# Chunked first pieces, small rows on another queue, and several reordered stages in a four-part decoder trunk

**Profile.** The page is one execution under the profiler, slowest core; times in us unless marked ns, Lnnn a source line. Parts: engine busy times, 40 slices in busy tenths (PEclk is TensorE's granted clock), DMA queues, the critical chain, the costliest instruction groups (busy, mean ns, idle before and its releaser), DMA issues.

```text
span 1626.6 us, 21965 instructions
## 1 busy us (share of the span) xinstructions
PE 1589.6 (98%) x8996; PEld 1341.9 (82%) x8996; DVE 1325.0 (81%) x1188; ACT 1059.7 (65%) x955; POOL 15.7 (1%) x17
## 2 busy tenths in 40 slices
PE   7999999998999999999999999999999999999997
PEld 6988888887999877888888888888888888888885
DVE  5767666666798578889888889889889888889886
ACT  5455343437633477777777777777777777777777
POOL 0000000000100100000000000000000000000000
PEclk9999999999999999999999999999999999999999
DMA  9534555544422357999999999998999998999990
GB/s 298 194 129 162 207 182 207 181 156 130 117 93 93 110 181 272 364 381 362 366 364 330 376 373 356 360 375 325 377 373 358 360 371 316 363 387 357 361 374 33
DMA packets 220191, 450.22 MB, mean 277 GB/s; under 512 B 10270, under 2 KB 58300, under 8 KB 220092
## 3 DMA queue, kind: packets, MB, share of 16 engines
q1 hardware_dynamic: 219404, 447.78, 76.5%
q10 hardware_dynamic: 688, 1.05, 0.2%
HBM read 447.75 MB, written 1.05 MB: 276 GB/s over the span
## 4 chain that ended last, share of the span: by engine, by line
PE 85%; DVE 7%; ACT 4%; issue 2%; DMA 0%; SPq 0%; DVEq 0%; ACTq 0%
PE ps L606 23%; PE ps L608 23%; PE ps L607 23%; PE ps L794 6%; DVE w_lo L2076 3%; PE ps L796 3%; ACT w_hi L1476 2%; PE ps L1038 2%; PE ps L650 1%; DVE odd L2380 1%; ACT L1488 0%; PE ps L659 0%; PE ps L1301 0%; PE ps L1303 0%; PE ps L1335 0%
## 5 line engine op out<-in xcount | busy, mean ns | idle before, releaser
L2076 DVE TENSOR_TENSOR w_lo<-raw,w_hi 128x2048 fp32r<-128x2048 f32 x421 | 957.8, 2292 | 180.4 <-ACT w_hi L1476 180.1
L1476 ACT ACTIVATE w_hi<-raw 128x2048 fp32r<-128x2048 f32 x421 | 806.2, 1916 | 200.8 <-PE ps L608 195.7
L606 PE MATMUL ps<-w_hi,x_both 128*128 128x512 f32 x1096 | 436.5, 398 | 6.4 <-DVE x_both L2100 3.8
L608 PE MATMUL ps<-w_hi,x_both 128*128 128x512 f32 x1096 | 428.9, 391 | 0.0
L607 PE MATMUL ps<-w_lo,x_both 128*128 128x512 f32 x1096 | 428.5, 391 | 0.0
L606 PEld LDWEIGHTS ps<-w_hi,x_both 128*128 128x128 f32 x1096 | 206.8, 189 | 50.6 <-issue 5.5
L608 PEld LDWEIGHTS ps<-w_hi,x_both 128*128 128x128 f32 x1096 | 206.6, 189 | 44.4
L607 PEld LDWEIGHTS ps<-w_lo,x_both 128*128 128x128 f32 x1096 | 207.1, 189 | 40.9
L606 PE MATMUL ps<-w_hi,ff 128*128 128x512 f32 x576 | 225.5, 391 | 0.0
L608 PE MATMUL ps<-w_hi,ff 128*128 128x512 f32 x576 | 224.4, 390 | 0.0
L607 PE MATMUL ps<-w_lo,ff 128*128 128x512 f32 x576 | 224.2, 389 | 0.0
(11 more groups left out here) (348 smaller groups left out, 1253.2 us busy)
## 6 DMA issues: line engine op xcount, KB each, us to landing
raw<-in_w_moe SPq DMA_DIRECT2D x336, 1024.0 KB, 6.7
raw<-in_w_dense SPq DMA_DIRECT2D x42, 1024.0 KB, 5.0
raw<-in_w_in_odd SPq DMA_DIRECT2D x16, 1024.0 KB, 5.6
raw<-in_w_in_even SPq DMA_DIRECT2D x12, 1024.0 KB, 10.5
raw<-in_w_ple_gate SPq DMA_DIRECT2D x8, 1024.0 KB, 6.1
raw<-in_w_out_even SPq DMA_DIRECT2D x4, 1024.0 KB, 5.4
raw<-in_w_out_odd SPq DMA_DIRECT2D x4, 1024.0 KB, 4.9
raw<-in_w_ple_proj SPq DMA_DIRECT2D x2, 1024.0 KB, 5.0
```

The costliest lines, as they stand in the source:

```text
L606: pe.matmul(acc, lh, rh, start=first, stop=False)
L608: return pe.matmul(acc, ll, rh, start=False, stop=final)
L1476: act.activation(w_hi[:, n % SPLIT, :], raw[:, slot, :], ACT.Copy).then_inc(hi_rdy, 1)
L2076: dve.tensor_tensor(w_lo[:, n % SPLIT, :], raw[:, slot, :], w_hi[:, n % SPLIT, :].bitcast(F32), ALU.subtract).then_inc(lo_rdy, 1)
```

**Starting point.**

- time, median of 3: 1630.36 us
- profiled execution: own time, span: 1628.4 us, 1626.6 us
- TensorE matmul busy: 1589.6 us (98%), granted clock 0.994
- VectorE busy: 1325.0 us (81%)
- ScalarE busy: 1059.7 us (65%)
- mean DMA rate over the span: 277 GB/s
- TensorE busy in 0 to 40 us, of 40: 29.12 us, granted clock 0.91
- in 80 to 120 us, of 40: 37.12 us, 0.96
- in 360 to 400 us, of 40: 35.17 us, 1.00
- in 600 to 640 us, of 40: 36.60 us, 0.96
- in 680 to 1580 us, of 900: 899.25 us, 1.00
- in 1600 to 1627 us, of 27: 17.38 us, 0.91

**Computes.**

```python
# SEQ 256, D_MODEL 1024, D_FF 3584, 8 experts, top 2, f32 throughout
def swiglu(xn, w1, w3, w2):
    return (jax.nn.silu(xn @ w1) * (xn @ w3)) @ w2

def reference(x, p, positions, ...):
    h = x
    for i in range(2):
        j = i // 2
        hn = rmsnorm(h, ln_mix[i])
        if i % 2 == 0:
            # combined input projection; 4-head differential attention and a gated short
            # convolution, concatenated, then one output projection
            h = h + even_mixer(hn, ...)
            h = h + swiglu(rmsnorm(h, ln_ffn[i]), w1_dense[j], w3_dense[j], w2_dense[j])
        else:
            # gated DeltaNet, 8 heads, chunked delta rule
            h = h + odd_mixer(hn, ...)
            # top-2-of-8 routed swiglu; the result does not depend on the blocking
            h = h + moe_swiglu(rmsnorm(h, ln_ffn[i]), w_router[j], w1_moe[j], w3_moe[j], w2_moe[j])
        gate = jax.nn.sigmoid(rmsnorm(h, ln_ple[i]) @ w_ple_gate[i])
        h = h + gate * (p[i] @ w_ple_proj[i])
    return rmsnorm(h, ln_final)
```

**Modification.** The small rows (gains, convolution weights, the identity) are loaded from ScalarE's queue, no longer from SyncE's ahead of the first weights. The first two pieces are split by halves of 1024 columns, between the norm's chunks, and TensorE takes them by chunks of 128 rows with both token tiles. In the mixer a table load, the heads' squares and the convolution's rounding change places. At the end of the dense MLP and in the delta net's front, splits move behind additions and norms. In the routing the tokens' ranks and selection come ahead of the softmax gates, TensorE gathers tokens before the gates are there, and the overflow tables are computed in six parts, one in each of six steps. In the tail the last gate column of the second token tile is computed in two halves, into two banks; VectorE takes its squares. The diff, cut:

```diff
@@ -528,21 +530,8 @@
...
             x_v = a["x"][0].rearrange("(t p) d -> p t d", p=P)
-            rows = [
-                (rows1[0:16, :], a["ln_mix"].rearrange("i (k p) -> (i k) p", p=P)),
-                (rows1[16:32, :], a["ln_ffn"].rearrange("i (k p) -> (i k) p", p=P)),
-                (rows1[32:48, :], a["ln_ple"].rearrange("i (k p) -> (i k) p", p=P)),
-                (rows1[48:49, :], a["subln_gain"]),
-                (rows1[49:50, :], a["onorm_gain"]),
-                (rows1[50:62, :], a["conv_w_short"].rearrange("o j (m p) -> (o j m) p", p=P)),
-                (rows2[0:96, :], a["conv_w_qkv"].rearrange("o j (m p) -> (o j m) p", p=P)),
-            ]
-            assert 16 * len(rows) == ROWS_IN
             sp.dma_start(h[:, 0, :], x_v[:, 0, :]).then_inc(x_in[0], 16)
             sp.dma_start(h[:, 1, :], x_v[:, 1, :]).then_inc(x_in[1], 16)
-            sp.dma_start(con[:, 0:P], a["con"][:, 0:P]).then_inc(id_in, 16)
-            for dst, src in rows:
-                sp.dma_start(dst, src).then_inc(rows_in, 16)
             for n, src in enumerate(static):
...
@@ -679,7 +668,16 @@
...
             pe.wait_ge(st_sb, 2)
-            both_tokens_out((4, 5), P_QKV_E, norm=0)
+            for n in range(2):
+                wh, wl = split_of(n, 512)
+                for k in range(4):
+                    if k % 2 == 0:
+                        pe.wait_ge(lo_rdy if k else dve_part, n + 1)
+                    first(0, 4 * n + k)
+                    for t in range(NT):
+                        xk = tuple(v[:, 4 * n + k, t * P:(t + 1) * P] for v in (xs_hi, xs_lo))
+                        last = product(ps[:, 4 + t, :], xk, (wh[:, k, :], wl[:, k, :]), n == 0 and k == 0, n == 1 and k == 3)
+                last.then_inc(piece_used, 1)
             both_tokens_out((6, 7), P_QKV_E + 2)
...
@@ -710,10 +708,15 @@
...
+            def conv_half(k):
+
+                if k % 2 == 0:
+                    pe.wait_ge(sc_lo, (k - 4) // 2 + 1)
+
             def mix_out(j, half):
...
                 split_wait(n)
-                tokens_out((2 * j, 2 * j + 1), (xs_hi, xs_lo), n, half, opening=1)
+                tokens_out((2 * j, 2 * j + 1), (xs_hi, xs_lo), n, half, opening=1, ready_k=conv_half if half else None)
...
@@ -747,7 +750,6 @@
...
             pe.wait_ge(sm_read, 2 * HEADS_A)
-            pe.wait_ge(sc_lo, 2)
             mix_out(0, 1)
...
@@ -1292,11 +1294,13 @@
...
-            def gather(banks):
+            def gather(banks, opening=False):
...
                         for t in range(NT):
+                            if opening and q == 0 and c == 0:
+                                pe.wait_ge(half_done, 4 + t)
                             chunk = slice((2 * q + c) * P, (2 * q + c + 1) * P)
...
@@ -1337,10 +1341,10 @@
...
             pe.wait_ge(m_hlo, 2 * NT)
+            pe.wait_ge(n_lo, KC * 5)
+            gather(G_FIRST, opening=True)
             pe.wait_ge(m_sel, 1)
-            pe.wait_ge(n_lo, KC * 5)
             pe.wait_ge(pp_sb, 1)
-            gather(G_FIRST)
             slots(4)
...
@@ -1442,7 +1446,7 @@
...
                 turn_h(5, half)
-            for j, half, t in ((0, 0, 0), (0, 0, 1), (0, 1, 0), (0, 1, 1), (1, 0, 0), (1, 1, 0), (1, 0, 1), (1, 1, 1)):
+            for j, half, t in ((0, 0, 0), (0, 0, 1), (0, 1, 0), (0, 1, 1), (1, 0, 0), (1, 1, 0)):
                 i = 2 * j + half
...
@@ -1456,6 +1460,15 @@
...
                     last.then_inc(gt_ps, 1)
+            for bank, cut in zip(LAST_BANK, (slice(0, SEQ), slice(SEQ, 512))):
+                for half in range(2):
+                    wh, wl = split_of(2, 512) if half == 0 else (
+                        w.rearrange("p (k n) -> p k n", n=512) for w in (last_hi, last_lo))
+                    for k in range(4):
+                        xk = tuple(v[:, 4 * half + k, P:2 * P] for v in (xs_hi, xs_lo))
+                        last = product(ps[:, bank, cut], xk, (wh[:, k, cut], wl[:, k, cut]),
+                                       half == 0 and k == 0, half == 1 and k == 3)
+                last.then_inc(gt_ps, 1)
...
@@ -1521,11 +1534,36 @@
...
+            rows = [
+                (rows1[0:16, :], a["ln_mix"].rearrange("i (k p) -> (i k) p", p=P)),
+                (rows1[16:32, :], a["ln_ffn"].rearrange("i (k p) -> (i k) p", p=P)),
+                (rows1[32:48, :], a["ln_ple"].rearrange("i (k p) -> (i k) p", p=P)),
+                (rows1[48:49, :], a["subln_gain"]),
+                (rows1[49:50, :], a["onorm_gain"]),
+                (rows1[50:62, :], a["conv_w_short"].rearrange("o j (m p) -> (o j m) p", p=P)),
+                (rows2[0:96, :], a["conv_w_qkv"].rearrange("o j (m p) -> (o j m) p", p=P)),
+            ]
+            assert 16 * len(rows) == ROWS_IN
+            act.dma_start(con[:, 0:P], a["con"][:, 0:P]).then_inc(id_in, 16)
+            for dst, src in rows:
+                act.dma_start(dst, src).then_inc(rows_in, 16)
             act.wait_ge(eps_set, 1)
             norm_std(0, lambda t: act.wait_ge(x_in[t], 16))
-            splits(0)
+
+            def part_hi(n, part):
+
+                act.wait_ge(raw_in[RAW_SLOT[n]], 16)
+                cut = slice(part * 2 * 512, (part + 1) * 2 * 512)
+                act.activation(w_hi[:, n, cut], raw[:, RAW_SLOT[n], cut], ACT.Copy).then_inc(hi_rdy if part else act_part, 1)
+
+            part_hi(0, 0)
             act.wait_ge(st_sb, 2)
-            norm_hi(0)
+            norm_hi(0, range(0, 2))
+            part_hi(0, 1)
+            norm_hi(0, range(2, 8))
+            part_hi(1, 0)
+            part_hi(1, 1)
+            ahead[0] = 2
             splits(2)
...
@@ -1572,15 +1610,18 @@
...
                 act.wait_ge(av_ps, hd + 1)
-                act.activation(oat[:, :, hd, :], ps[:, 5, 0:SEQ].rearrange("p (t v) -> p t v", t=NT), ACT.Copy)
+                act.activation(oat[:, :, hd, :], ps[:, 5, 0:SEQ].rearrange("p (t v) -> p t v", t=NT), ACT.Copy).then_inc(o_sb, 1)
+
+            def head_squares(hd):
+                act.wait_ge(o_sb, hd + 1)
                 for t in range(NT):
                     at = t * HEADS_A + hd
-                    last = act.activation(osq[:, t, hd, :], ps[:, 5, t * P:(t + 1) * P], ACT.Square,
-                                          accum_out=oss[:, at:at + 1])
-                last.then_inc(o_sb, 1)
+                    last = act.activation(osq[:, t, hd, :], oat[:, t, hd, :], ACT.Square, accum_out=oss[:, at:at + 1])
+                return last
...
                 act.wait_ge(mix_conv, 2 * m + 2)
+                act.wait_ge(piece_used, P_CONV_E + 6)
                 act.activation(xs_hi[:, 4 + 2 * m:6 + 2 * m, :], mix_c[:, 2 * m:2 * m + 2, :], ACT.Copy).then_inc(sc_hi, 1)
...
@@ -1592,20 +1633,23 @@
...
             heads_in(0)
+            head_squares(0)
             exps(2)
...
             heads_in(1)
+            head_squares(1)
             exps(3)
...
             splits(P_OUT_E + 1)
+            sc_first(0)
             heads_in(2)
-            load_table(ACT.Sqrt)
             probs_in(3)
-            sc_first(0)
+            head_squares(2)
             sc_first(1)
             heads_in(3)
-            act.wait_ge(o_sb, HEADS_A)
+            link(head_squares(3))
+            load_table(ACT.Sqrt)
             act.activation(osd[:, 0:8], oss[:, 0:8], ACT.Sqrt, scale=1.0 / P, bias=eps5[:, 0:1]).then_inc(o_sd, 1)
...
@@ -1678,8 +1722,8 @@
...
                 squared(3, t, 0, H_AT[3][0] - 1 + t)
+            splits(P_GATE_E + 5)
             norm_hi(3, range(0, 4))
-            splits(P_GATE_E + 5)
             act.wait_ge(gate_ps, 2)
...
@@ -1889,7 +1933,12 @@
...
             small_out(1, 2 * NE, 0)
+            def proj_out(j, t):
+                act.activation(pp[:, t, j * 512:(j + 1) * 512], ps[:, 4 + 2 * j + t, :], ACT.Copy).then_inc(pp_sb, 1)
+
             load_table(ACT.Exp)
+            act.wait_ge(gt_ps, 1)
+            proj_out(0, 0)
             act.wait_ge(lg_max, 1)
...
@@ -1897,11 +1946,6 @@
...
-            def proj_out(j, t):
-                act.activation(pp[:, t, j * 512:(j + 1) * 512], ps[:, 4 + 2 * j + t, :], ACT.Copy).then_inc(pp_sb, 1)
-
-            act.wait_ge(gt_ps, 1)
-            proj_out(0, 0)
             splits(P_MOE + 2)
...
@@ -2018,21 +2062,33 @@
...
             load_table(ACT.Sigmoid)
-            for n, (t, j) in enumerate(((0, 0), (1, 0), (0, 1), (1, 1))):
-                if n == 3:
-                    load_table(ACT.Sigmoid)
+            def out_scaled(t):
+
+                act.wait_ge(rs_rdy, 5 * NT + t + 1)
+                act.activation(hn[:, t, 0:512], hn[:, t, 0:512], ACT.Copy, scale=rstd[:, 6, t:t + 1]).then_inc(act_part, 1)
+
+            for n, (t, j) in enumerate(((0, 0), (1, 0), (0, 1))):
                 act.wait_ge(gt_ps, n + 2)
...
                                scale=rstd[:, 5, t:t + 1]).then_inc(sgm_sb, 1)
-                if j == 1:
+                if n == 2:
                     load_table(ACT.Sqrt)
...
```

(214 more changed lines are left out.)

**Predicted.** TensorE, busy in 98% of the span, was taken as the bound, with roughly 37 us of idleness to fill. Terms summed to 12 us, cut to 9 to 10 for new waits, giving 1621 us, range 1616 to 1627.

**Outcome.** The kernel now needs 0.97% less time.

The changed kernel takes 1614.2 us (median, 1614.1 to 1614.25), against 1630.09 us for the kernel before on the same chip (1629.48 to 1630.43): a ratio of 0.9903, 95% interval 0.9886 to 0.992. It is faster, and by more than the forecast: 1621 us was predicted with 1616 us as the lower end. The two profiled executions took 1628.4 and 1614.1 us, and their spans differ by 14.3 us. What follows explains these 14.3 us. The other 1.6 us between the medians belong to the scatter of the kernel before, whose executions in this study lie between 1627.6 and 1630.43 us. That scatter goes with the clock: those with a mean granted clock of 0.992 or 0.993 took 1629.3 us or more, those with 0.995 or 0.996 took 1627.6 to 1629.4 us. The profiled one, with 0.994, was quicker than the median.

A forecast was written before the change was run, and what follows sets the result against it.

The forecast's parts named there:

- That TensorE bounds the kernel and that only its idle time can be filled: Whole kernel: TensorE busy in 98% of the span, no computation removed, so only roughly 37 us of idleness can be filled.
- The start: First product: earlier, halved first piece; transposes of x become the limit, x's squares start about 1 us later; 2.5 us off.
- The mixer: End of the even mixer: last head's 2.7 us wait shrinks as a table load comes later, fewer low-clock matmuls; 2.5 us.
- The MLP end: End of the dense MLP: adding the second half before the splits removes most of 3.3 us of waiting; 2.5 us.
- The delta front: Front of the delta net: a gain of 0.5 us, stated without further detail.
- The routing: Start of the experts: gathering tokens before the gates takes perhaps 1.5 us out of about 3.4 us of idleness.
- The tail: Kernel end: last column in halves, squares on VectorE and first table load out of the way save 2.5 us.
- The discount of 2 to 3 us: Whole sum: some of the 12 us returns as new waits on the in-order engines, leaving 9 to 10.
- The strongest way to a slower kernel: Start loses 3 us to small transfers and ScalarE's queue; smaller tables stall first expert pair; 1632 us; no own chance given.

**Why the time fell by more than predicted.**

**The cause of the measured outcome.** TensorE, which does the same products in both kernels, waits less for the in-order VectorE and ScalarE (its idle time fell from 37.0 to 28.8 us), and in the profiled execution it no longer runs at its lower clock, 1.2 GHz, at three places (its busy time fell from 1589.6 to 1583.5 us, and 5.6 us of that lie in those three stretches). That is 8.2 and 6.1 us of the 14.3 us between the two profiled spans, 1626.6 and 1612.3 us. Runs with single parts put back bear out the waits: overflow tables in one block on VectorE cost 2.5 us of the trace, a 1.28 us table load ahead of the last attention head's copy 2.6 us (1.5 us of wait, the rest clock), and the first gather behind the gates 1.8 us. The forecast of 1621 us missed mainly at two steps: it gave the overflow tables' division nothing, and it left TensorE's clock out of almost every term.

**That TensorE bounds the kernel and that only its idle time can be filled** was half right. The direction and the places were right. But the budget of 37 us of idle time left the clock out: 6.1 us came out of TensorE's busy time. The prediction priced a few products at low clock in the mixer and nothing at the start and the routing, though the profile before gave a granted clock of 0.91 for the first 40 us and 0.96 for 600 to 640 us.

**The start, 2.5 us, measured 2.9 us.** The size was right and the path was not. The prediction took the transposes of x as the new limit, with x's squares 1 us later. The squares did start 1.2 us later (5.92 us against 4.68), but TensorE first waits for the last small row, issued from ScalarE at 3.9 us and landed 5.2 us on, so that the transposes ended 2.2 us later (13.3 against 11.1 us) and the first product came only 1.07 us earlier. The rest came from the clock: before, fifteen products between 14.9 and 21.1 us ran at half the clock, behind an idle time of 3.8 us, and in the profiled execution of the changed kernel none did. By 22 us it was 3.95 us ahead. Of this 1.1 us was given back at 31 us, where a weight's low part stands behind the rotary sines on ScalarE. That limit caps the start: with the small rows alone moved the kernel was within 0.1 us of the changed one in the trace (1614.77 us), and with the first pieces' halves alone it was 0.35 us ahead (1613.62 us), though its products ran at half rate up to 16.1 us. So in these runs the start's gain did not hang on how soon the clock rose.

**The mixer, 2.5 us, measured 3.4 us.** The mechanism was right. The last head's wait fell from 2.7 to 0.7 us, and 1.35 us came from the clock behind it. With only the table load put back the wait was 2.2 us, the next 3.4 us ran at a granted clock of 0.50, and 2.6 us were lost in the profiled execution (1616.91 us). Two others took 1615.14 and 1615.76 us, with a mean granted clock of 0.998 and not 0.997, so the clock's part probably does not come each time.

**The MLP end, 2.5 us, measured 2.5 us** (6.29 to 8.74 us ahead). The second half's addition no longer stands behind a split of 2.29 us, and the waits there fell from 3.3 to 1.0 us. This is read from the two traces; no run isolated it.

**The delta front, 0.5 us, measured 1.6 us.** Two waits lie there: one of 1.6 us fell to 1.0 us, and one of 0.9 us, for a copy on ScalarE behind another, went altogether. The prediction gave no row for this term. This is read from the two traces alone; no run isolated it.

**The routing, 1.5 us, measured 4.8 us: this step failed.** The prediction looked at the 1.0 us wait at the first gather. The gather came 0.8 us earlier (the wait itself fell from 1.0 to 0.4 us), and the half-rate stretch behind it (608.2 to 611.6 us, clock 0.50) gave 1.3 us. The larger part, 2.7 us, came from the division of the overflow tables, which the prediction named only as a risk, for the small operations between the splits. Before, they were one block of some 3.6 us on VectorE between a weight's low part and the gating that TensorE waited for. Put back in one block they cost 2.5 us of the trace, with TensorE waiting 0.5 us for the gating and 1.5 us for the low part behind it (1616.99 us, against 1614.2 us).

**The tail, 2.5 us gained, measured 0.85 us lost: this step failed too, the other way.** The prediction took the first table load to be out of the way. It stayed ahead of the last sigmoid, since the first tile's root needs the other table just before. What was halved on ScalarE became a longer row of small operations on VectorE. With the old tail in the changed kernel the trace's tail was 0.83 us shorter (the median, 1613.97 us, is too close to 1614.2 us to show it). The Trainium skill ("ScalarE: Activation LUTs", section "What ACT_TABLE_LOAD costs") gives about 1283 ns for a table load; the trace agrees, with 1.28 us each time, and two of them enclose the last sigmoid in either tail.

**The discount of 2 to 3 us from a sum of 12, for new waits,** had no row behind it, and no such loss was found between 635 and 1607 us, where the lead stays within 0.03 us of 15.15. The sum itself would have given 1618 us, inside the range. Terms that were too small by 5.7 us together and one that was too large by 3.35 us turn the 12 us into the 14.3 us of the traces. So that the sum comes as close as it does is partly luck: two misses stand against each other.

**The strongest way to a slower kernel** (1632 us: small transfers and ScalarE's queue make the start lose 3 us, and the tables' small operations make TensorE wait) did not come. The small transfers did delay the first transposes, from 7.07 to 9.31 us. But the halves and the earlier weights still brought the first product 1.07 us forward, and what the start loses before 31 us is taken back there. That the clock was already up at the first product was luck of the profiled execution: with the same start (in the kernel with only the table load put back) the wait was 0.32 us and the first products still ran at half rate. The small operations between VectorE's splits, the other half of this rival, did not make TensorE wait: the lead grew by 2.7 us there.

**The clock is only partly explained.** After idle times of 3.8, 2.7, 2.2 and 1.02 us a granted clock of 1.00 had become 0.50. After 2.5 us (the MLP's end of the kernel before), 2.34 us (the gather held back behind the gates), 1.5 us (behind the tables in one block) and 1.07 us it had not. So the length of the gap alone does not decide. The Trainium skill ("TensorE: Matmul & The Clock Gate", section "Part 1: The HAM clock gate") says that the clock follows the array's recent activity as a free-running counter sees it, so that the number of slow products differs from run to run. The two gathers agree with this, but no run here shows the counter. How much of the 6.1 us another execution would show stays open. The profiled execution before was one of the quicker, with a mean granted clock of 0.994 where the slowest had 0.992, so the 15.9 us between the medians probably hold more of the clock, not less.

**What to carry to other kernels.**

- Where one engine is 98% busy, read each place where it waits, and add what its clock costs behind the wait: here 6.1 of 14.3 us were busy time that vanished.
- A block of tiny operations or a table load on an in-order helper engine costs the bound engine most of its length when it stands between a result and its user (2.5 us for a block of 3.5 us, 1.5 us for a load of 1.28 us with its small activation), and about 1 us more in the executions in which the clock falls behind the wait. Divide it or move it one place on. At a start, look for the next limit before you add a second remedy.
- Halving the last step can lose when the engine that takes the pieces becomes the longest chain and a table load stays ahead of the step (0.83 us lost here).

**What the runs showed of the hardware that was not expected.**

- An idle time of 1.02 us of TensorE was followed by 3.4 us at a granted clock of 0.50, and one of 2.34 us at the same place in the program was followed by full speed. So was one of 2.54 us at 371 us of the kernel before.
- The granted clock in the profile has no record of low clock ahead of the first rise. With the rows on SyncE's queue and the first pieces in halves it reads 1.00 for 13.0 to 16.4 us, while 512-column products start 0.43 us apart up to 16.1 us, nearly twice the 0.23 us of full speed. The spacing of the products is the surer sign at a start. The clock first rose at different points of the same start: ahead of the first product in the profiled changed kernel, and about 1 us behind it in the kernel with only the table load put back.
- The last of the small rows let the first transpose start between 9.31 and 10.43 us in six executions with the rows on ScalarE's queue (6.78 and 7.07 us in the two with them on SyncE's), and in four of the other executions the delay against 9.31 us (0.2 to 1.1 us) went through to the end of the span; with the first pieces whole the limit at 31 us caught it.
